# A hybrid decoder step: x turned by row tiles, key gathers issued during the first projections, and the last down matrix taken by column halves

### Which function is being tuned?

```python
xn = rmsnorm(x, g_attn)
cq, ckv, kr, gq, gk, gv, gg, ga, z_mla, z_gla = jnp.split(xn @ w_in, split_idx, axis=-1)
q = (rmsnorm(cq, g_q) @ w_uq).reshape(B, S, MLA_HEADS, QK_NOPE + QK_ROPE)
# sample rows: the keys of the past come from pages of the cache
past_lat = cache_lat[page_table].reshape(Bd, past_len, KV_LORA)
past_rope = cache_rope[page_table].reshape(Bd, past_len, QK_ROPE)
...
mem_k, mem_v = rmsnorm(mem, g_mem) @ w_mk, rmsnorm(mem, g_mem) @ w_mv
h = x + (sigmoid(z_mla) * o_mla + sigmoid(z_gla) * o_gla) @ w_out
h = h + cross_attend(rmsnorm(h, g_cross), mem_k, mem_v, w_mq, w_mo)
for e in range(N_EXPERTS):                      # top 4 of 32 for each row
    a = xt @ w_gate_up[e] + b_gate_up[e]
    gate = jnp.minimum(a[:, :D_FF], 7.0)
    up = jnp.clip(a[:, D_FF:], -7.0, 7.0)
    hid = (up + 1.0) * gate * jax.nn.sigmoid(1.702 * gate)
    out = out + combine[:, e:e + 1] * (hid @ w_down[e] + b_down[e])
y = rmsnorm(h + out, g_final)
```

### Which lines change?

At the start, both prompt tiles of x come on one queue ahead of the weights, and TensorE turns the sample tile, the first and then the second prompt tile, each when it has landed. The first half of `in_a` comes and is multiplied in two quarters. The page numbers are spread by a product in the midst of the first projections, the gathers of keys begin as soon as their indices are there, and VectorE turns keys between its other early work; the small weights are loaded after the fourth gather, two clearings of buffers move from VectorE to GpSimd, and the memory key weight is loaded ahead of the query weight. At the end, the last down matrix is loaded and multiplied by halves of its columns into two banks. The first half is copied out and partly added to the rows while the second half is under way. The eight sample rows are kept as four quarters of 256 columns on four groups of 32 partitions. The final norm and the stores follow in another order, on two queues.

The diff, cut to its core:

```diff
...
-RING = [("in_a", "kr"), ("uq", "qr3"), ("mk", "mk3"), ("mv", "mv1"), ("gv0", "gv3"), ("gq", "gq3"), ("gk", "gk3"), ("gv1", "gv7"),
+RING = [("in_a", "kr"), ("mk", "mk3"), ("uq", "qr3"), ("mv", "mv1"), ("gv0", "gv3"), ("gq", "gq3"), ("gk", "gk3"), ("gv1", "gv7"),
...
+KEY_ORDER = (0, 4, 7, 1, 2, 3, 5, 6) + tuple(range(8, 16))
...
-            sp.dma_start(x_tok[:, 0, :], x_prompt[0, 0:P, :]).then_inc(S("x_loaded"), 16)
+            sp.dma_start(x_tok[:, 0, :], x_prompt[0, 0:P, :]).then_inc(S("x_first_loaded"), 16)
+            sp.dma_start(x_tok[:, 1, :], x_prompt[0, P:PROMPT, :]).then_inc(S("x_loaded"), 16)
...
-                    sp.dma_start(dst[:, 0:KC // 2, :], src[:, 0:KC // 2, :]).then_inc(S("in_a_first_half"), 16)
+                    sp.dma_start(dst[:, 0:2, :], src[:, 0:2, :]).then_inc(S("in_a_first"), 16)
+                    sp.dma_start(dst[:, 2:4, :], src[:, 2:4, :]).then_inc(S("in_a_second"), 16)
                     sp.dma_start(dst[:, KC // 2:KC, :], src[:, KC // 2:KC, :]).then_inc(S(f"slot{RING_SLOT[n]}_loaded"), 16)
...
                 if name == "in_a":
+                    sp.dma_start(table[:, 0:N_PAGES - KEPT], consts[:, KEPT:N_PAGES]).then_inc(S("mem_loaded"), 16)
+                    sp.dma_start(m_tok, mem_prompt[0].rearrange("(t p) d -> p t d", p=P)).then_inc(S("mem_loaded"), 16)
                     sp.dma_start(C[:, P:KEPT], consts[:, P:KEPT]).then_inc(S("const_loaded"), 16)
-                    sp.dma_start(m_tok, mem_prompt[0].rearrange("(t p) d -> p t d", p=P)).then_inc(S("mem_loaded"), 16)
-                    sp.dma_start(table, consts[:, KEPT:]).then_inc(S("const_loaded"), 16)
                     sp.dma_start(wuk, w_uk[0].rearrange("r h n -> r (h n)")).then_inc(S("uk_loaded"), 16)
+                    sp.dma_start(table[:, N_PAGES - KEPT:], consts[:, N_PAGES:]).then_inc(S("const_loaded"), 16)
...
                 for i, n in enumerate(LAST_DOWN_SLOT):
                     sp.wait_ge(S(f"slot{n}_used"), p * (NE // 2 + 1) + NE // 2)
-                    sp.dma_start(slot(n)[:, 0:2 * D].rearrange("p (c n) -> p c n", n=D), down_of(NE - 1, i // 2)[:, 2 * (i % 2):2 * (i % 2) + 2, :])\
+                    sp.dma_start(slot(n)[:, 0:2 * D].rearrange("p (c n) -> p c n", n=512), down_of(NE - 1, i % 2)[:, :, 512 * (i // 2):512 * (i // 2) + 512])\
                         .then_inc(S(f"slot{n}_loaded"), 16)
...
             pool.wait_ge(S("idx"), 2)
-            pool.wait_ge(S("turn_full"), TI["m7"] + 1)
-            for n in range(16):
-                if n >= 4:
-                    pool.wait_ge(S("keys_turned"), n - 3)
-                gather_past(n, True)
...
+            pool.wait_ge(S("x_turned"), KC)
+            pool.wait_ge(S("token_sums"), 3)
+            for i, n in enumerate(KEY_ORDER):
+                if i >= 4:
+                    pool.wait_ge(S("keys_turned"), i - 3)
+                gather_past(n, True, i % 4)
+                if i == 3:
+                    load_small_weights()
+                if i == 7:
+                    lin_full(pool, "qr3")
+                    nc.gpsimd.memset(q_blocks, 0.0)
+                    nc.gpsimd.memset(past_wide, 0.0).then_inc(S("q_copies"), 1)
...
             pe.wait_ge(S("dve_step"), 1)
-            zero_products(12)
+            def turn_rows(tt):
+                t0, n = TILES[tt]
+                for c in range(KC):
+                    if c >= 6:
+                        turned(pe, f"gains{c - 6}")
+                    mm = nc.tensor.transpose(X_BANK[c][:, t0:t0 + n], x_tok[0:n, tt, c * P:(c + 1) * P], ident[0:n, 0:n])
+                    if tt == 1:
+                        mm.then_inc(S("x_turned"), 1)
+            zero_products(5)
             pe.wait_ge(S("units_loaded"), 16)
-            pe.wait_ge(S("gains_loaded"), 16)
+            pe.wait_ge(S("gains_and_sample_loaded"), 32)
             turn("gains0", [(0, gain_rows[0:32, :])])
             turn("gains1", [(0, gain_rows[32:N_GAINS, :])])
...
+            zero_products(2)
+            turn_rows(2)
+            pe.wait_ge(S("x_first_loaded"), 16)
+            turn_rows(0)
+            zero_products(5)
+            pe.wait_ge(S("x_loaded"), 16)
+            turn_rows(1)
...
-            pe.wait_ge(S("in_a_first_half"), 16)
-            input_half("cq0", 0, P, 0)
-            input_half("cq1", P, P, 0)
-            input_half("ckv", C_CKV, P, 0)
-            input_half("kr", C_KR, ROPE, 0)
+            for first, last, loaded in ((0, 2, "in_a_first"), (2, 4, "in_a_second")):
+                pe.wait_ge(S(loaded), 16)
+                input_part("cq0", 0, P, first, last)
+                input_part("cq1", P, P, first, last)
+                input_part("ckv", C_CKV, P, first, last)
+                input_part("kr", C_KR, ROPE, first, last)
+            pe.wait_ge(S("x_copied"), KC)
+            pe.wait_ge(S("pages"), 1)
+            pe.wait_ge(S("mem_loaded"), 32)
+            nc.tensor.matmul(SCORE_BANK[:, 0:16], con("spread", 16), pages[0:16, :], start=True, stop=True).then_inc(S("page_rows"), 1)
             w_ready(pe, "in_a")
-            input_half("cq0", 0, P, 1)
-            input_half("cq1", P, P, 1)
-            pe.wait_ge(S("x_copied"), KC)
+            input_part("cq0", 0, P, 4, KC)
+            input_part("cq1", P, P, 4, KC)
...
             def last_down_rows(n, p):
-                pe.wait_ge(S("hT"), n + 1)
+                pe.wait_ge(S("hT"), n + 1 + p)
                 for i, j in enumerate(LAST_DOWN_SLOT):
+                    if i == 2:
+                        pe.wait_ge(S("y_rows"), 2 * n + 4)
+                    if i == 3:
+                        pe.wait_ge(S("hT"), n + 2 + p)
+                        add_sample_rows(0)
+                        add_prompt_rows(1, 0)
                     pe.wait_ge(S(f"slot{j}_loaded"), 16 * ((p + 1) * (NE // 2 + 1) + earlier_loads(j, p, NE // 2 - 1)))
-                    for c in range(2):
-                        mm = down_product(2 * i + c, slot(j)[:, D * c:D * c + D], last_hT, B[3])
+                    for c in range(4):
+                        k = 4 * (i % 2) + c
+                        for half in range(2):
+                            a = 512 * c + 256 * half
+                            mm = nc.tensor.matmul(B[3 + i // 2][CAP * half:CAP * half + CAP, 0:256],
+                                                  last_hT[:, k % 4, CAP * (k // 4):CAP * (k // 4) + CAP], slot(j)[:, a:a + 256], start=(k == 0), stop=(k == KC - 1))
                     mm.then_inc(S(f"slot{j}_used"), 1)
...
-                rows_of_residual(2)
+                samples_of_residual()
...
-            def add_to_rows(done):
-                for tt, (t0, n) in enumerate(TILES):
-                    for g in range(2):
-                        mm = nc.tensor.matmul(Y_BANK[tt][g][0:n, :], wselT[:, t0:t0 + n], y_rows[:, 512 * g:512 * g + 512], start=False, stop=True)
-                        if done:
-                            mm.then_inc(S(done), 1)
+            def samples_of_residual():
+                for c in (0, 2, 4, 6, 1, 3, 5, 7):
+                    j, a = c // 2, P * (c % 2)
+                    nc.tensor.matmul(SAMPLE_BANK[32 * j:32 * j + 32, a:a + P], h_T[:, c, T - 32:T], ident, start=(c % 2 == 0), stop=False)
+            def add_prompt_rows(tt, g):
+                return nc.tensor.matmul(Y_BANK[tt][g][:, :], wselT[:, P * tt:P * tt + P], y_rows[:, 512 * g:512 * g + 512], start=False, stop=True)
+            def add_sample_rows(g):
+                for j in (2 * g, 2 * g + 1):
+                    mm = nc.tensor.matmul(SAMPLE_BANK[32 * j:32 * j + 32, 0:256], wselT[:, T - 32:T], y_rows[:, 256 * j:256 * j + 256], start=False, stop=True)
+                return mm
+            def add_last_rows(experts_done, signal):
+                mm = add_prompt_rows(0, 0)
+                if signal:
+                    mm.then_inc(S("sum_rows"), 1)
+                pe.wait_ge(S("y_rows"), experts_done)
+                mm = add_sample_rows(1)
+                if signal:
+                    mm.then_inc(S("sum_rows"), 1)
+                for tt in range(2):
+                    mm = add_prompt_rows(tt, 1)
+                    if signal:
+                        mm.then_inc(S("sum_rows"), 1)
...
+            pe.wait_ge(S("sum_squared"), 2)
+            for j in range(4):
+                mm = nc.tensor.matmul(SAMPLE_SUM[32 * j:32 * j + 32, 0:1], eyes[:, 0:32], y_mean[:, 4:5], start=True, stop=True)
+            mm.then_inc(S("square_sums"), 1)
...
-            act.dma_start(gain_rows[0:N_GAINS, :], gains).then_inc(S("gains_loaded"), 16)
-            act.dma_start(x_tok[0:SAMPLE, 2, :], x_sample[:, 0, :]).then_inc(S("x_loaded"), 16)
-            act.dma_start(x_tok[:, 1, :], x_prompt[0, P:PROMPT, :]).then_inc(S("x_loaded"), 16)
+            act.dma_start(gain_rows[0:N_GAINS, :], gains).then_inc(S("gains_and_sample_loaded"), 16)
+            act.dma_start(x_tok[0:SAMPLE, 2, :], x_sample[:, 0, :]).then_inc(S("gains_and_sample_loaded"), 16)
...
```

(139 more changed lines are left out.)

142 lines of the change are left out of this document (46 added, 96 removed).

### What did one profiled run look like?

One profiled execution on the slowest core, in us unless ns is written; L12 is line 12 of the kernel. 1 busy time (PEld: TensorE's weight loads), 2 busy tenths in 40 slices (PEclk: granted clock), 3 DMA queues, 4 the chain that ended last, 5 costly groups with the idle time before them and its releaser, 6 DMA issues.

```text
span 1356.3 us, 17073 instructions
## 1 busy us (share of the span) xinstructions
PE 1304.1 (96%) x6899; PEld 692.5 (51%) x6899; DVE 364.0 (27%) x796; ACT 253.4 (19%) x566; POOL 101.4 (7%) x133
## 2 busy tenths in 40 slices
PE   9999999999999999999998998989999998998988
PEld 7848887788887344344243433424434343342433
DVE  3864433211456222113021111202212112120212
ACT  4314345221125111011110101101011011010102
POOL 2652221001200000000000000000000000000000
PEclk9999999999999999999999989999999999999999
DMA  9894567548969999999999999999999999999996
GB/s 325 285 363 156 202 242 246 197 145 309 293 234 377 389 417 426 429 428 429 428 429 429 429 428 428 428 429 423 430 428 430 427 430 428 431 427 428 430 425 263
DMA packets 64898, 499.03 MB, mean 368 GB/s; under 512 B 5967, under 2 KB 7352, under 8 KB 39768
## 3 DMA queue, kind: packets, MB, share of 16 engines
q1 hardware_dynamic: 51424, 453.37, 81.1%
q0 software_dynamic: 13216, 44.50, 9.7%
q10 hardware_dynamic: 216, 0.58, 0.1%
HBM read 491.34 MB, written 7.08 MB: 367 GB/s over the span
## 4 chain that ended last, share of the span: by engine, by line
PE 75%; DMA 20%; DVE 1%; POOL 1%; issue 1%; SPq 0%; ACT 0%; ACTq 0%; DVEq 0%; POOLq 0%
PE bank L1348 22%; PE bank L804 17%; PE bank L1368 13%; DMA arena<-in_w_down 10%; DMA ring<-in_w_gate_up 9%; PE bank L1401 4%; PE bank L1332 4%; PE bank L754 1%; PE bank L1357 1%; PE bank L838 1%; PE bank L1363 1%; PE bank L1285 1%; PE bank L1182 1%; PE bank L767 1%; DMA ring<-in_cache_kv_latent,arena 1%
## 5 line engine op out<-in xcount | busy, mean ns | idle before, releaser
L1348 PE MATMUL bank<-ring,arena 128*64 128x512 f32 x1536 | 344.8, 597 | 6.4 <-DMA ring<-in_w_gate_up 6.4
L1368 PE MATMUL bank<-arena 128*64 128x512 f32 x1000 | 229.3, 609 | 30.2 <-DMA arena<-in_w_down 30.2
L804 PE MATMUL bank<-arena,ring 128*128 128x264 f32 x1008 | 230.7, 388 | 0.0
L1348 PEld LDWEIGHTS bank<-ring,arena 128*64 128x64 f32 x1536 | 104.3, 137 | 222.4 <-issue 206.9
L804 PEld LDWEIGHTS bank<-arena,ring 128*128 128x128 f32 x1008 | 189.4, 190 | 36.0 <-issue 4.4
L1368 PEld LDWEIGHTS bank<-arena 128*64 128x64 f32 x1000 | 70.4, 140 | 173.9 <-issue 129.0
L2607 DVE TENSOR_TENSOR resid<-resid,bank 128x264 f32<-128x264 f32 x128 | 54.8, 429 | 355.0 <-PE bank L1401 353.5
L1348 PE MATMUL bank<-arena 128*64 128x512 f32 x512 | 115.5, 593 | 3.5 <-DMA arena<-in_w_gate_up 3.5
L2612 DVE TENSOR_SCALAR arena<-bank 128x512 f32<-128x512 f32 x32 | 22.0, 688 | 340.8 <-PE bank L1348 340.8
L1566 ACT ACTIVATE arena<-bank 128x264 f32<-128x264 f32 (+6 forms) x129 | 51.0, 403 | 165.9 <-PE bank L804 126.8
L1946 ACT COPY arena<-bank 64x512 f32<-64x512 f32 x63 | 36.5, 580 | 232.9 <-PE bank L1368 232.1
(11 more groups left out here) (364 smaller groups left out, 933.2 us busy)
## 6 DMA issues: line engine op xcount, KB each, us to landing
ring<-in_w_gate_up SPq DMA_DIRECT2D x94, 2048.0 KB, 28.9
arena<-in_w_down SPq DMA_DIRECT2D x62, 2048.0 KB, 22.2
arena<-in_w_gate_up SPq DMA_DIRECT2D x32, 2048.0 KB, 28.8
ring<-in_w_in SPq DMA_DIRECT2D x10, 2048.0 KB, 11.4
out<-arena POOLq DMA_DIRECT2D x8, 512.0 KB, 5.0
ring<-v_rows POOLq DMA_DIRECT2D x8, 512.0 KB, 6.0
ring<-in_w_o_mla SPq DMA_DIRECT2D x2, 2048.0 KB, 8.9
ring<-in_w_o_gla SPq DMA_DIRECT2D x2, 2048.0 KB, 15.2
```

Of the source, the lines that this page charges most:

```text
L804: mm = nc.tensor.matmul(lin_bank(name)[0:m, 0:width], w(ring_name, nk, cols)[:, k, a:a + m], rhs[:, k, 0:width], start=(k == 0), stop=(k = ...
L1348: mm = nc.tensor.matmul(B[i // 2][CAP * (i % 2):CAP * (i % 2) + CAP, :], xg[:, k, CAP * e:CAP * e + CAP], slot(n)[:, a:a + 512], start=Fal ...
L1368: mm = nc.tensor.matmul(bank[CAP * half:CAP * half + CAP, :], hidden[:, k % 4, CAP * (k // 4):CAP * (k // 4) + CAP], weights[:, 512 * half ...
```

### How fast was the old version?

| what | value |
|---|---|
| time, median of 3 runs | 1359.85 us (1358.98 to 1360.79) |
| the profiled execution's own time, its span | 1358.12 us, 1356.3 us |
| TensorE busy (matmul) | 1304.1 us, 96% of the span |
| VectorE, ScalarE, GpSimd busy | 364.0, 253.4, 101.4 us |
| DMA, mean over the span | 368 GB/s, 499.03 MB |
| chain that ended last: TensorE, DMA | 75%, 20% |

### What was expected?

The prediction took TensorE to bound the kernel's start and the expert weights, at 428 GB/s, to bound it later. It summed 1359.85 - 3.0 - 1.2 = 1355.6 us, with a range of 1352.3 to 1359.0.

### What happened to the run time?

New time over old: 1.0013, so close to no change.

| what | before | after |
|---|---|---|
| time, median of 20 runs | 1359.2 us (1358.26 to 1362.8) | 1361.36 us (1359.26 to 1363.33) |
| ratio, 95% interval | | 1.0013 [1.0007, 1.0019] |
| span of the profiled execution | 1356.3 us | 1359.6 us |
| TensorE busy | 1304.1 us | 1306.9 us |

The change costs 0.9 to 2.6 us where 4.2 us were forecast as a gain.

What follows compares the result with a forecast made beforehand.

Steps and rivals of the forecast that it cites:

- 3.0 from the start: Kernel start: 2.8 us off the path from transposing x tiles as they land, counted as 3.0 since x leads its queue.
- 1.2 from the end: Kernel end: about 2 us of TensorE's tail go, part is given back, the norm is queued tighter; 1.2 us counted.
- only the last tile's transposes follow its landing: Kernel start: only eight of 24 chunk transposes follow the last x tile's landing, 1.4 us of 4.26; 2.8 us saved.
- The earlier gathers bring some tenths: Key gathers near the start: leaving the keys' path brings at most some tenths, as TensorE idled only 0.9 us there.
- The rival named ahead: Start, 12.3 to 33 us: early gathers delay first projection weights, 8 us lost against 4.2 won, 1363.6 us; chance of slower 0.10.
- Time saved at the start moves the whole stream: Whole kernel: loads wait for slots that TensorE frees, so time saved at the start should move the whole stream forward.
- about 2 us of TensorE's tail go, 1.2 net: Kernel end: two of six products leave the tail, two sample ones become narrower; about 2 us go, 1.2 us counted.
- 0.8 us given back: Kernel end: prompt products put ahead of the last slot give back part of the about 2 us, leaving 1.2 us counted.

### Why was the prediction wrong?

The forecast was 4.2 us less, 3.0 from the start and 1.2 from the end. The measured result is 1.0013 [1.0007, 1.0019] of before, 0.9 to 2.6 us more. The main cause is that the end became 1.0 us longer and the start gained nothing to set against it. From the last long wait for weights to the end of the span the kernel took 54.0 us before, 54.1 with only the start of the change put in, and 55.1 with only its end. TensorE reached the same work near 640 us at 640.5 and 641.1 us in the two traces with the old start, and at 640.3 to 642.3 in the seven with the new one.

**The start: "only the last tile's transposes follow its landing" failed.** The forecast let eight of the 24 transposes, 1.4 us, follow the landing of the last prompt tile, and so took TensorE for idle until then. No wait for a prompt tile stands in any trace of the new start. TensorE waits for the small sample tile, which comes with the gains and landed at 4.2 to 5.4 us. From there on its own work sets the time, but for up to 0.4 us of waiting for the first copies: the gains, two products of zeros, 24 transposes (4.55 us without the filler) and, between the prompt tiles, the filler of five products of zeros, 1.7 to 2.1 us. Most of this ran at half the clock, which the old start had left behind when its transposes began (the last section has the rows). From that landing to the first projection it is 7.4 to 8.3 us in the seven traces with the filler, and 6.1 in the one without. With the whole change but without the filler the projections began at 10.31 us instead of 11.62, TensorE kept 1.3 us at 640 us, and the kernel took 1.0003 [0.9994, 1.0012] of before. The filler stood in the diff, and I counted the transposes and not it. The rest of the 3.0 us was never there: even without filler the projections begin only 2.1 us earlier than the 12.37 of before, and their first 56 records take 0.4 us longer (7.87 and 3.76 instead of 11.23). From the first projection to the same work near 640 us it takes 628.6 to 628.7 us in all eight traces with the new start, against 628.1 to 628.2 with the old: 0.5 us lost in all, the 0.4 among them.

**"The earlier gathers bring some tenths" is not shown.** TensorE works 42.79 of 43.40 us in their old stretch instead of 42.50, but with only the end of the change, where the gathers are where they were, it worked 42.78. The rival named ahead, that they delay the weights of the first projections and cost 8 us, did not come about: DMA moved 401 GB/s instead of 361 there, and TensorE waited for no weight. The kernel did become slower, but not in that way.

**"Time saved at the start moves the whole stream": borne out by the time.** The 1.3 us that TensorE kept at 640 us without the filler came with a time lower by 1.4 to 1.9 us. Its trace shows less: at the last long wait for weights it was 0.35 us ahead of the whole change.

**The end: "about 2 us of TensorE's tail go, 1.2 net" failed in the net.** The tail did shrink, by more than forecast: the row sums end 3.5 us behind the last down matrix instead of 6.3. The reordered last pair of experts saves another 1.0 us. What the forecast held for 0.8 us given back was 4.7, in three places, here by the trace of the kernel with only the end changed. First, 2.1 us: from the half before it to its own end the last down matrix took that much longer (1.6 to 2.3 us in all eight traces with the new end). 1.62 us of row sums stand ahead of its last quarter, and where they were moved behind it TensorE waited 1.09 us for the weights instead. These come in pieces of 2 KB at 385 to 389 GB/s, against 415 in pieces of 8 KB. Second, 1.4 us: from the last row sum to the last store's issue it is 4.5 us instead of 3.1, through ScalarE's copy and table load, which the long sums had hidden, and a small product on TensorE that began 0.8 us after the last sum. The Trainium skill's page "ScalarE: Activation LUTs", section "What ACT_TABLE_LOAD costs", gives about 1283 ns for such a load; the trace agrees with 1.28 us. Third, 1.2 us: from the last issue to the last byte it is 3.3 us instead of 2.1. The first prompt tile's store, which left 2.6 us ahead of the second before, now leaves with it, and 1 MB of stores runs for 3.1 us at the very end of the whole change (1355.8 to 1358.9 us).

The runs that took these places one by one did not shorten the time. Moving ScalarE's table load into an idle stretch changed nothing (1.0017 of before). Doing that and moving the small product ahead brought the last issue 1.4 us forward and the end 0.3 us, since 1.1 us of stores at 21 GB/s followed. Leaving out the first store took that slow rest away, and only about 0.3 us besides, so the meeting of the stores is the smaller part of the third place.

**What stays open.** The traces give 1.0 us at the end and nothing clear at the start, and the measured difference is 0.9 to 2.6. Only the start (1.0005 [0.9996, 1.0015] of before) and only the end (1.0004 [0.9995, 1.0013]) add up to 1.2 us, each within its noise. The landing of the same weights near 1303 us varied by 3.9 us between the ten profiled executions, more than the rest to be explained. Why the first projections take longer, and how often the slow rest of the stores occurs in runs without a profile, no run shows.

### What carries over to other kernels?

Before a transfer is counted as the end of a wait, read whether its consumer waits for it at all, and count filler and small tiles as work: at the lower clock a transpose of eight rows took 0.11 us and one of 128 rows 0.21. A shortened stage uncovers what ran beside it; follow the tail on every engine, down to the last byte of the last store. When data is asked for in smaller pieces, price the stream again. One pair of traces is not enough for some tenths of a microsecond: the start of the projections moved by 2.1 us between seven traces of the same start.

### What did the runs show of the hardware that was not expected?

In one trace TensorE's clock fell behind a wait for weights, and in three others it did not fall behind longer waits at the same place. In the profile of the whole change TensorE waited 2.18 us for the second half of the last but two down matrix, and the granted clock fell from 1.00 to 0.50 (1.2 GHz instead of 2.4) for the work behind it; before, the same wait was 1.14 us and the clock stayed. The timeline of TensorE in the kernel before:

```profile
1302.26 3.65 PE L1368 MATMUL bank<-arena 128*64 128x512 f32 x16 [1.14 <-DMA arena<-in_w_down]
```

The same in the kernel after:

```profile
1303.09 5.35 PE L1387 MATMUL bank<-arena 128*64 128x512 f32 x16 [2.18 <-DMA arena<-in_w_down]
```

A window of the kernel after within it (granted clock, DMA share and GB/s last):

```profile
1304.00:1305.00 1.00, 1.00 (x4) 0.24 (x2) 0.00 (x0) 0.00 (x0) 0.00 (x0) 0.50 1.07 459
```

The same 16 records took 1.7 us longer than in the kernel before. That is not part of the change's price: the seven other kernels with the new end show 3.65 us there. Nor does the length of the wait settle it. At the same place, without the filler at the start, the wait was longer:

```profile
1302.74 3.65 PE L1386 MATMUL bank<-arena 128*64 128x512 f32 x16 [2.68 <-DMA arena<-in_w_down]
```

Without the first prompt store it was 2.29 us and without the sample stores 2.69, and 3.65 us followed each time. What made the clock fall in the one trace is open.

At the start the clock rose later than before. The old start fills TensorE's time with twelve products of zeros from 1.48 us on, without a break; the new one works five and then waits 0.3 to 1.6 us for the sample tile. In the kernel before, the products of zeros follow each other at 0.21 us a record until about 7 us and at 0.11 behind that; the trace's first entry of the granted clock, at its full level, stands at 6.8 us. (The clock column of the views shows 1.00 ahead of the first entry too, so the spacing of the records decides.) With the new start this entry, and the change of spacing with it, stands at 9.8 us in the whole change and at 10.7 to 14.0 us in the seven other traces, so part of the new start's transposes and fillers ran at the lower level (1.2 GHz instead of 2.4). The eight transposes of the last prompt tile lie behind it in the whole change:

```profile
10.20 1.04 PE L829 MATMUL bank<-consts_sb,ring 128*128 128x128 f32 x8
```

And ahead of it in the trace without the sample stores:

```profile
11.78 1.92 PE L827 MATMUL bank<-consts_sb,ring 128*128 128x128 f32 x8
```

What a longer stretch of zeros ahead of the sample tile would give back, no run shows.

A skipped block seems to have a price on TensorE too. The small product of the sample's squares stands behind the block for further passes, which is skipped. It began 0.78 to 0.97 us after the last row sum in four traces. In three of them ScalarE's sum of squares, which it waits for, ended 0.2 us after that row sum; in the fourth, with ScalarE's table load moved ahead, it had ended 1.1 us before, and 0.97 us passed all the same. Put ahead of the skip, the product followed the sum before it at once. In a fifth trace, with the row sums behind the last quarter, it followed at once although it stood behind the skip; there more sums in a row stood ahead of it. The Trainium skill's page "Runtime: NRT & Kernel Launch", section "Instruction fetch mechanics", says that a taken branch to code outside the prefetched window waits for a fetch; no trace here shows that fetch as the cause of the wait.
